# Normalisation ahead of the weight split, and one page unit ahead of an output's scaling, in a decoder step

### Which function is being tuned?

```python
s = jnp.einsum('bqhcd,bkhcd->bhcqk', qblk, k) * scale
s = jnp.where(dist >= 0, s - slopes * dist, NEG_INF)
p = jax.nn.softmax(s, axis=-1)
a = p[:, :, 0] - lam * p[:, :, 1]
o = jnp.einsum('bhqk,bkhd->bqhd', a, v)
...
od = rms_norm(o, g_sub) * (1.0 - lam_init)     # "the output's scaling"
cat = jnp.concatenate([od * silu(gd), ow * silu(gw), om * silu(gm)], axis=-1)
y = x + jnp.einsum('bse,ed->bsd', cat, w_out)
```

### What does the change do?

The normalisation P moves from its rank among the jobs to the head of the slot, in front of the split of the weights, on ScalarE and on VectorE. In a slot with the scaling C of a differential output, only the first page unit stands in front of the scaling; all the others come behind it, where before all of the slot's units (up to two) stood in front.

```diff
         waits = any(kind == "C" and STEPS[what][0] == "diff" for kind, what in jobs)
-        rank["dk"] = rank["dv"] = 3.5 if waits else 8
-        for kind, what in sorted(jobs, key=lambda j: rank.get(j[0], 6)):
+        ahead = next((job for job in jobs if job[0] in ("dk", "dv")), None) if waits else None
+        for kind, what in sorted(jobs, key=lambda job: 3.5 if job == ahead else rank.get(job[0], 6)):
...
 # ScalarE
             def slot(s, jobs):
+                for kind, what, use in jobs:
+                    if kind == "P":
+                        step_probs(what)
                 if 2 <= s < N_SPLITS - AHEAD:
                     split_hi(s + AHEAD)
...
-                    elif kind == "P":
-                        step_probs(what)
...
 # VectorE
+                for kind, what, use in jobs:
+                    if kind == "P":
+                        step_probs(what, use)
                 if 2 <= s < N_SPLITS - AHEAD:
                     split_lo(s + AHEAD)
...
-                    elif kind == "P":
-                        step_probs(what, use)
```

### What does the profiler show before the change?

One profiled execution on the slowest core, in us unless ns is written; L12 is line 12 of the kernel. 1 busy time (PEld: TensorE's weight loads), 2 busy tenths in 40 slices (PEclk: granted clock), 3 DMA queues, 4 the chain that ended last, 5 costly groups with the idle time before them and its releaser, 6 DMA issues.

```text
span 1010.4 us, 23560 instructions
## 1 busy us (share of the span) xinstructions
PE 981.7 (97%) x7911; PEld 960.8 (95%) x7911; DVE 775.5 (77%) x2777; ACT 392.8 (39%) x893; POOL 60.8 (6%) x122
## 2 busy tenths in 40 slices
PE   7999999999999999999999999999999999999995
PEld 7999999999989999989999998999999999999995
DVE  6682277777889878999998867699995786588874
ACT  6772222223323323323232433222444365555552
POOL 0100000000000000000110000000000200000002
PEclk9999999999999999999999999999999999999998
DMA  9963289989988988887877677996662424334424
GB/s 280 301 182 111 66 265 272 291 250 272 275 217 257 275 229 261 257 226 229 255 220 233 192 244 206 244 328 202 182 188 67 147 75 147 104 98 145 126 85 169
DMA packets 298870, 206.44 MB, mean 204 GB/s; under 512 B 62976, under 2 KB 252022, under 8 KB 298102
## 3 DMA queue, kind: packets, MB, share of 16 engines
q1 hardware_dynamic: 247598, 197.52, 64.7%
q10 hardware_dynamic: 51152, 7.42, 4.4%
HBM read 193.12 MB, written 11.76 MB: 203 GB/s over the span
## 4 chain that ended last, share of the span: by engine, by line
PE 72%; DVE 12%; DMA 6%; issue 6%; ACT 2%; SPq 1%; POOL 0%; ACTq 0%; DVEq 0%; POOLq 0%
PE z L1158 54%; PE z L1184 9%; DVE v_acc L1980 3%; DVE w_lo L1750 2%; DMA pages<-in_cache_mem_k_dram 2%; DMA pages<-in_cache_k_win_dram 2%; PE s_ps L1217 1%; DVE pages L1952 1%; PE o_ps L1254 1%; ACT w_hi L1415 1%; DMA pages<-in_cache_v_diff_dram 1%; DVE turned L1990 1%; PE s_ps L1090 1%; PE t_ps L1244 1%; PE t_ps L1204 1%
## 5 line engine op out<-in xcount | busy, mean ns | idle before, releaser
L1158 PE MATMUL z<-act_hi,w_hi 128*128 128x260 f32 (+1 forms) x2048 | 442.8, 292 | 0.9 <-DVE w_lo L1750 0.7
L1158 PE MATMUL z<-act_hi,w_lo 128*128 128x260 f32 (+1 forms) x2048 | 422.5, 283 | 0.0
L1158 PE MATMUL z<-act_lo,w_hi 128*128 128x260 f32 (+1 forms) x2048 | 421.8, 282 | 0.0
L1158 PEld LDWEIGHTS z<-act_hi,w_hi 128*128 128x128 f32 x2048 | 323.1, 189 | 9.6 <-issue 3.4
L1158 PEld LDWEIGHTS z<-act_lo,w_hi 128*128 128x128 f32 x2048 | 319.9, 188 | 0.0
L1158 PEld LDWEIGHTS z<-act_hi,w_lo 128*128 128x128 f32 x2048 | 319.8, 188 | 0.0
L1415 ACT ACTIVATE w_hi<-w_raw 128x512 fp32r<-128x512 f32 x302 | 186.1, 627 | 251.0 <-PE z L1158 186.2
L1750 DVE TENSOR_TENSOR w_lo<-w_raw,w_hi 128x512 fp32r<-128x512 f32 x302 | 206.3, 686 | 99.7 <-ACT w_hi L1415 99.4
L1952 DVE CUSTOM_DVE_ANT_0 pages<-pages,q_bc 128x128 f32<-128x128 f32 x640 | 143.7, 285 | 32.3 <-DMA pages<-in_cache_k_win_dram 12.5
L1980 DVE SCALAR_TENSOR_TENSOR v_acc<-pages,dec_a,v_acc 128x256 f32<-128x256 f32 x224 | 93.6, 477 | 1.8 <-DMA pages<-in_cache_v_diff_dram 1.6
L1545 ACT ACTIVATE probs<-probs,st_n 128x128 f32<-128x128 f32 (+3 forms) x48 | 26.8, 559 | 96.6 <-DVE st_n L1891 96.6
(11 more groups left out here) (238 smaller groups left out, 1066.1 us busy)
## 6 DMA issues: line engine op xcount, KB each, us to landing
w_raw<-in_w_in_dram SPq DMA_DIRECT2D x224, 256.0 KB, 4.8
pages<-in_cache_k_diff_dram SPq DMA_DIRECT2D x128, 256.0 KB, 5.4
pages<-in_cache_v_diff_dram SPq DMA_DIRECT2D x128, 256.0 KB, 3.6
w_raw<-in_w_out_dram SPq DMA_DIRECT2D x64, 256.0 KB, 2.7
w_raw<-in_w_mem_kv_dram SPq DMA_DIRECT2D x32, 256.0 KB, 6.8
cat<-in_x_prompt_dram SPq DMA_DIRECT2D x8, 1024.0 KB, 5.8
q_bc<-q_rows_dram SPq DMA_DIRECT2D x32, 256.0 KB, 6.8
pages<-in_cache_mem_k_dram SPq DMA_DIRECT2D x16, 256.0 KB, 6.6
```

Source lines behind the costliest of these rows:

```text
L1158: last = nc.tensor.matmul(zb[:, bank, 0:b - a], lhs[:, w], rhs[:, kt, a:b], start=(kt == 0 and m == 0), stop=(kt == KT - 1 and m == 2))
```

### What were the times without the change?

| what | value |
|---|---|
| time, median of three runs | 1013.65 us |
| profiled execution: its time | 1012.19 us |
| profiled execution: its span | 1010.4 us |
| PE busy | 981.7 us (97%) |
| DVE busy | 775.5 us (77%) |
| ACT busy | 392.8 us (39%) |
| DVE busy from 400 to 500 us | 93.78 us |
| PE busy from 400 to 500 us | 96.58 us |
| granted TensorE clock from 25 to 900 us | 1.00 |
| DVE key unit, L1952, of 4 operations | 285 ns each, and 81 ns to read each sum |
| DVE value unit, L1980, most of 2 operations | 477 ns each |

### What happened to the run time?

New time over old: 1.0028, so close to no change.

The kernel became slower: 1016.19 us, the median of 15 runs (1014.46 to 1018.74), against 1013.5 us of the kernel before in 15 runs beside them. The ratio is 1.0028, with a 95% interval of 1.0019 to 1.0036. The profiled execution took 1016.39 us, with a span of 1014.6 us.

The account below looks back on a forecast made before the run. The prediction took TensorE, busy for 97% of the span, to bound the kernel. Its sum was 1013.65 - 4 - 1 + 1 = 1009.65, about 1009.8 us, with a range of 1006.5 to 1014.2 us.

Parts of the forecast that it names:

- 4 us won on waits for probabilities: Attention stretch: 0.7 us or more of lead for each normalisation takes about 4 of TensorE's 5.6 us of waits.
- 1 us won on waits for the scaled output: Attention stretch: about 0.9 us less in front of an output's scaling takes about 1 of TensorE's 2.8 us.
- 1 us given back: VectorE waits longer for rstd and ScalarE's half; little shows, weights being split three slots ahead: 1 us lost.
- the four waits that the prediction wanted to shrink: TensorE, about 240 to 806 us: probabilities by ScalarE 2.6 + 0.8, by VectorE 2.2, scaled output 2.8; at most 8.4 us.
- The way to slower that was named: 32 steps times 0.91 us hold VectorE back 29 us; a fifth returns, 6 us, against some 3 won: 1016.5 us; slower 0.12.

### Why was the prediction wrong?

The prediction was 1009.8 us (1006.5 to 1014.2): 4 us won on waits for probabilities, 1 us won on waits for the scaled output, 1 us given back. Measured were 1016.19 us.

- **The main cause.** In the memory and dilated steps the change put ScalarE's normalisation in front of ScalarE's half of the weights, and VectorE, which needs that half for its own split, waits behind both. With ScalarE's order alone put back the kernel took 1008.87 us, 0.9962 times (0.9947 to 0.9977) the kernel before, where the whole change was 1.0028 times (1.0019 to 1.0036) it. With the normalisation at the head of the slot in the memory and dilated steps alone, on both engines, it took 1019.61 us, 1.0067 times (1.0044 to 1.009) the kernel before.
- **How it happens.** The normalisation needs VectorE's reciprocal, and VectorE's split needs ScalarE's half. With ScalarE's order put back, ScalarE makes the half while it would have waited for the reciprocal. In the changed kernel the order is reciprocal (VectorE), scaling (ScalarE, 0.72 us in a step of 512 keys), half (ScalarE, 0.61 us), split (VectorE), one behind the other in one slot; in the step read VectorE idles 1.38 us ahead of this split, and not at all with ScalarE's order put back. The Trainium skill says in "PSUM — Partial Sum Buffer", Engine vs sequencer instructions, that the queues of ScalarE, VectorE and GpSimd are strict FIFO; the rows of this step agree with it, since VectorE started nothing else in its 1.38 us.
- **The step that failed.** The prediction saw that VectorE would wait longer for ScalarE's half. It held that little of this would show, because weights are split three slots ahead and TensorE waited for none, and gave back 1 us for this and for a longer wait for the rstd (the factor from GpSimd that the output's scaling needs) together. The order that causes the first of these, in the memory and dilated steps alone, cost 7.45 us. The prediction looked at the wrong receiver: what comes late is less the weights than the work that stands behind the split on VectorE's queue, such as the next step's reciprocal. In one dilated step VectorE stood 2.19 us for the half between two reciprocals, which came 10.19 us apart where they had been 7.90 us apart, and TensorE's wait for the probabilities rose from 0.20 to 1.57 us. With the order of the memory and dilated steps as the only change, TensorE's waits for probabilities that ScalarE normalises rose from 3.4 to 7.6 us, those for a split of weights from none to 1.3 us.
- **Where it failed.** In the kernel with that order alone VectorE's wait for the half rose from 0.9 to 13.6 us from 550 to 700 us, where the memory steps lie, and TensorE's idle time there did not rise (4.4 and 4.2 us): there little showed, as forecast. From 700 to 810 us, in the dilated steps, TensorE's idle time rose from 1.8 to 7.6 us.
- **The term with the wrong sign.** The prediction took about 4 us off the 5.6 us of waits for probabilities in all steps alike. In the differential steps, where VectorE normalises and ScalarE takes no part, this held: the wait went from 2.2 to 0.5 us, and with these steps alone the kernel took 1007.34 us, 4.8 us less than the kernel before beside it. In the others it went from 2.6 + 0.8 to 5.4 + 1.5 us. With the wait for the scaled output (2.8 to 1.0 us) the four waits that the prediction wanted to shrink were 8.4 us before and 8.4 us after.
- **The smaller part.** The prediction expected about 1 us from one page unit fewer in front of the output's scaling. Alone this took 1014.74 us, 1.0019 times (1.0006 to 1.0031) the kernel before. The wait for the scaled output did fall (2.8 to 1.6 us), but VectorE now stood idle for the rstd 16.3 us in place of 7.8, and TensorE's wait for probabilities that VectorE normalises rose from 2.2 to 4.7 us.
- **The way to slower that was named** was of this kind (VectorE held back by the scaling, a fifth of it returning at TensorE), with 1016.5 us at a chance of 12%; 1016.19 us was measured. That the numbers meet is in part luck. It counted 32 steps of 0.91 us, 29 us in all; but the 32 are operations in 24 steps, two in each of the 8 memory steps (0.91 us for both) and one in each of the 16 dilated ones (0.40 to 0.73 us), together some 16 us, of which a fifth is 3 us and not 6. In the runs VectorE's wait for the half rose by 23.3 us (28.8 to 52.1) with these steps alone, and the time by 7.45 us, about a third of that. The trace before gave some reason for a higher chance: in the memory step read ScalarE stood 1.86 us for the reciprocal, so VectorE was the later of the two there.
- **What stays open.** With ScalarE's order put back the kernel has the page unit's rule and VectorE's early reciprocals, and took 0.9962 times (0.9947 to 0.9977) the time before; with the differential steps alone it was 0.9954 (0.9936 to 0.9972). Whether the page unit's rule still costs anything once the differential normalisation stands ahead, or the early reciprocals of the other steps win anything, is not told apart by these intervals. Nor were the memory and the dilated steps run apart; that the loss lies in the dilated ones rests on the stretches of the traces, and why the memory steps are spared is not shown.

### What carries over to other kernels?

Where two in-order engines hand work to each other in both directions within one slot, moving a job to the head on both can chain them: place on each engine first what the other waits for and what needs nothing from it. Price a new wait of an engine by all that stands behind it on that engine's queue, not only by the one result that is late. Look at each kind of step by itself before moving a job forward in all of them; here the move won 4.8 us in the differential steps, where only VectorE normalises, and lost 7.45 us in the others, where both engines take part.

### What was not expected of the hardware?

In the profiled execution of the kernel after, TensorE, busy without a gap from 645 us on, waited 2.1 us for a split of weights near 650 us, and less than 1 us after the wait the granted clock fell for a while from its upper level (2.4 GHz) to half of it (1.2 GHz). Each line has a stretch and its length in us, then busy us and instructions of PE, PEld (TensorE's weight loads), DVE, ACT and POOL, the granted clock, the DMA share and GB/s; the last line is the part at the lower level:

```profile
645.00:650.00 5.00, 3.58 (x30) 3.37 (x28) 1.74 (x17) 0.00 (x0) 0.00 (x0) 1.00 1.03 229
650.00:655.00 5.00, 4.29 (x23) 4.33 (x24) 3.68 (x20) 1.32 (x3) 0.00 (x0) 0.66 1.12 269
655.00:660.00 5.00, 5.00 (x44) 5.00 (x44) 3.70 (x14) 1.70 (x3) 0.20 (x1) 1.00 1.15 324
651.50:654.80 3.30, 3.30 (x18) 3.30 (x17) 1.98 (x16) 0.63 (x1) 0.00 (x0) 0.50 1.12 258
```

In the slice with a mean granted clock of 0.66 TensorE began 23 matmuls in 4.29 busy us, in the next 44 in 5.00 us. At the pace of the next slice the 23 would have taken 23 x 5.00 / 44 = 2.6 us, so by this estimate the lower clock cost some 1.7 us beside the 2.1 us of the wait. It was seen once, in one trace, and it is not what made the kernel slower: seven of the 15 runs had a mean granted clock of 0.997 over the span, against 0.994 in this one, and they took 1014.46 to 1018.74 us, with a median of 1016.63.
